# Applying the causal mask of the mLSTM chunk weights by a multiply after the exponential

### Which function is being tuned?

```python
def mlstm_chunkwise(q, k, v, i_pre, log_f):
    ...
    causal = jnp.tril(jnp.ones((L, L), dtype=bool))
    def step(carry, xs_c):
        C, n, m = carry
        qb, kb, vb, ib, fb = xs_c
        b = jnp.cumsum(fb, axis=-1)
        D = jnp.where(causal, b[..., :, None] - b[..., None, :] + ib[..., None, :], -jnp.inf)
        inter = b + m[..., None]
        m_t = jnp.maximum(inter, D.max(-1))
        w_inter = jnp.exp(inter - m_t)
        s_mat = jnp.exp(D - m_t[..., None]) * jnp.einsum('bhtd,bhsd->bhts', qb, kb)
        num = (w_inter[..., None] * jnp.einsum('bhtd,bhde->bhte', qb, C)
               + jnp.einsum('bhts,bhse->bhte', s_mat, vb))
        ...

def hybrid_layer(x, c, ...):
    h = x * (1.0 + scale[:, None, :]) + shift[:, None, :]
    proj = h @ w_in + b_in        # split into q, k, v, z / q, k, v, o, z, i, f / two merge gates
    y_sb = (stick_breaking(...) * silu(sb_z)) @ w_sb_proj
    qk = jax.nn.silu(causal_depthwise_conv(jnp.concatenate([ml_q, ml_k], -1), conv_w, conv_b))
    ...
    y_ml = (head_norm(mlstm_chunkwise(...)) * jax.nn.sigmoid(ml_o) * jax.nn.silu(ml_z)) @ w_ml_proj
    y = (jax.nn.sigmoid(g_sb) * y_sb + jax.nn.sigmoid(g_ml) * y_ml) @ w_out
    return layer_norm(alpha * x + (1.0 + gate) * y, ln_g, ln_b)
```

### What was edited?

Before, one DVE instruction takes the minimum of the exponent and 0 and adds -1e4 at the barred places. After, a `tensor_scalar` takes the minimum alone, the exponential runs unmasked, and a new DVE instruction, in slot 2 behind that slot's scans, multiplies `m_w` by a mask of ones and zeros. `chunk_scores` waits for the new instruction in place of the exponential. The constant is built from `ones`, so one memset and its count go.

```diff
--- before.py
+++ after.py
@@ -38,7 +38,6 @@
 EPS = 1e-5
 SOFT_CAP = 30.0
 EXP_CAP = 2.0 ** 62
-BARRED = -1.0e4
 
 
 OFF_SB = [0, W_SB, 2 * W_SB, 3 * W_SB]
@@ -234,7 +233,7 @@
         next_q, next_k = lt("next_q", [P, S]), lt("next_k", [P, S])
         next_v, next_g = lt("next_v", [P, S]), lt("next_g", [P, S])
         earlier = lt("earlier", [P, P])
-        barred = lt("barred", [P, P])
+        notbefore = lt("notbefore", [P, P])
         sel_all = lt("sel_all", [P, NH, P])
         tok = lt("tok", [P, NC, 4, NH])
         dec = lt("dec", [P, NC, NH])
@@ -342,7 +341,7 @@
 
         conv_acc, conv_done, conv_pad = sem("conv_acc"), sem("conv_done"), sem("conv_pad")
         conv_exp, conv_cap, conv_log, conv_sig = sem("conv_exp"), sem("conv_cap"), sem("conv_log"), sem("conv_sig")
-        w_sum, w_exp = sem("w_sum"), sem("w_exp")
+        w_sum, w_exp, w_mask = sem("w_sum"), sem("w_exp"), sem("w_mask")
         state_zero = sem("state_zero")
         var_done, rstd_ln, rstd_exp = sem("var_done"), sem("rstd_ln"), sem("rstd_exp")
         hn_done, yml_stored = sem("hn_done"), sem("yml_stored")
@@ -517,17 +516,16 @@
             g.memset(ident[:], 0.0).then_inc(consts, 1)
             g.memset(ones[:], 1.0).then_inc(consts, 1)
             g.memset(sel_all[:], 0.0).then_inc(consts, 1)
-            g.memset(barred[:], 0.0).then_inc(consts, 1)
-            pool.wait_ge(consts, 4)
+            pool.wait_ge(consts, 3)
             g.affine_select(out=ident[:], in_=ident[:], compare_op=ALU.not_equal, fill=1.0, base=0,
                             pattern=[[-1, P]], channel_multiplier=1).then_inc(consts, 1)
             g.affine_select(out=earlier[:], in_=ones[:], compare_op=ALU.is_gt, fill=0.0, base=0,
                             pattern=[[-1, P]], channel_multiplier=1).then_inc(consts, 1)
-            g.affine_select(out=barred[:], in_=barred[:], compare_op=ALU.is_ge, fill=BARRED, base=0,
+            g.affine_select(out=notbefore[:], in_=ones[:], compare_op=ALU.is_ge, fill=0.0, base=0,
                             pattern=[[1, P]], channel_multiplier=-1).then_inc(consts, 1)
             g.affine_select(out=sel_all[:], in_=sel_all[:], compare_op=ALU.not_equal, fill=1.0, base=0,
                             pattern=[[-1, NH], [0, P]], channel_multiplier=1).then_inc(consts, 1)
-            pool.wait_ge(consts, 8)
+            pool.wait_ge(consts, 7)
             g.affine_select(out=sel_all[:], in_=sel_all[:], compare_op=ALU.not_equal, fill=1.0, base=-32,
                             pattern=[[-1, NH], [0, P]], channel_multiplier=1).then_inc(consts, 1)
             pool.dma_start(r_bias[0:2 * NH, :], b_in[0, OFF_IF:OFF_GSB].rearrange("(p a) -> p a", a=1))\
@@ -624,7 +622,7 @@
                         ins.then_inc(w_first_used, 1)
 
 
-            pe.wait_ge(consts, 5)
+            pe.wait_ge(consts, 4)
             pe.wait_ge(params_in, 16 * 7)
             t.transpose(misc_ps[0][:, 0:P], prm[:], ident[:]).then_inc(m_filled[0], 1)
 
@@ -1541,9 +1539,12 @@
                 dve.wait_ge(bm_in, i * 16 + 16)
                 u = h_tok[:, 0, :].unsqueeze(2).to_broadcast((P, NC, P))
                 link(v.tensor_tensor(m_w[:], m_w[:], u, ALU.add))
-                v.scalar_tensor_tensor(out=m_w[:], in0=m_w[:], scalar=0.0,
-                                       in1=barred[:].unsqueeze(1).to_broadcast((P, NC, P)),
-                                       op0=ALU.min, op1=ALU.add).then_inc(w_sum, 1)
+                v.tensor_scalar(m_w[:], m_w[:], 0.0, None, ALU.min).then_inc(w_sum, 1)
+
+            def mask_chunk_weights(i):
+                dve.wait_ge(w_exp, i + 1)
+                v.tensor_tensor(m_w[:], m_w[:], notbefore[:].unsqueeze(1).to_broadcast((P, NC, P)), ALU.mult)\
+                    .then_inc(w_mask, 1)
 
             def weighted_keys(i):
                 for n in range(2):
@@ -1555,7 +1556,7 @@
             def chunk_scores(i, cc):
                 dve.wait_ge(m_filled[0], m_count(0, i, F_CHUNK + 2 * cc) + 1)
                 if cc == 0:
-                    dve.wait_ge(w_exp, i + 1)
+                    dve.wait_ge(w_mask, i + 1)
                 v.tensor_tensor(m_s[:], misc_ps[0][:, 0:P], m_w[:, cc], ALU.mult).then_inc(m_drained[0], 1)
                 dve.wait_ge(m_filled[1], m_count(1, i, F_CHUNK + 2 * cc) + 2)
                 v.scalar_tensor_tensor(out=m_state[:], in0=m_state[:], scalar=h_dec[:, cc:cc + 1],
@@ -1654,6 +1655,8 @@
                         gate_y(i, 0)
                     tasks(i, p0, p1, last)
                     stick_left(i, s)
+                    if s == 2:
+                        mask_chunk_weights(i)
                     if s == 3:
                         conv_silu(i, 1)
                     if s >= 4:
```

### Where does the old version spend its time?

One profiled execution on the slowest core, in us unless ns is written; L12 is line 12 of the kernel. 1 busy time (PEld: TensorE's weight loads), 2 busy tenths in 40 slices (PEclk: granted clock), 3 DMA queues, 4 the chain that ended last, 5 costly groups with the idle time before them and its releaser, 6 DMA issues.

```text
span 1011.1 us, 14217 instructions
## 1 busy us (share of the span) xinstructions
PE 949.2 (94%) x4965; PEld 761.4 (75%) x4965; DVE 597.0 (59%) x1096; ACT 456.8 (45%) x811; POOL 174.1 (17%) x146
## 2 busy tenths in 40 slices
PE   2399999999999999999999999999999999988995
PEld 2267877888878888778888778788788888866883
DVE  2854786665795655775647857544653332265666
ACT  1133466664475563656544756524742222242221
POOL 1101022322032230132320133211100000002220
PEclk9789999999999999999999999999999999999998
DMA  8702121110311102211113101115722211233232
GB/s 289 253 12 59 45 60 42 33 40 24 93 41 40 33 21 62 73 31 41 31 31 94 42 22 43 32 53 189 237 55 61 52 41 41 94 107 102 84 112 96
DMA packets 78083, 73.64 MB, mean 73 GB/s; under 512 B 4792, under 2 KB 66360, under 8 KB 78044
## 3 DMA queue, kind: packets, MB, share of 16 engines
q1 hardware_dynamic: 73116, 58.31, 19.8%
q0 software_dynamic: 2624, 8.54, 2.5%
q10 hardware_dynamic: 2304, 6.29, 1.6%
HBM read 64.59 MB, written 8.40 MB: 72 GB/s over the span
## 4 chain that ended last, share of the span: by engine, by line
PE 82%; DVE 10%; issue 3%; DMA 2%; ACT 2%; SPq 1%; POOL 0%; DVEq 0%; ACTq 0%; POOLq 0%
PE bank L620 42%; PE bank L600 9%; PE bank L602 9%; PE bank L601 9%; PE bank L733 3%; PE bank L717 3%; PE bank L706 1%; DVE m_q L1524 1%; DMA x_rows<-in_x 1%; DMA a_raw<-in_w_ada 1%; PE bank L746 1%; DVE a_acc L1297 1%; DVE m_q L1536 1%; PE bank L689 1%; PE bank L707 1%
## 5 line engine op out<-in xcount | busy, mean ns | idle before, releaser
L620 PE MATMUL bank<-hH,wH 128*128 128x512 f32 x704 | 280.9, 399 | 0.7 <-DVE wL L1311 0.7
L620 PE MATMUL bank<-hL,wH 128*128 128x512 f32 x704 | 279.0, 396 | 0.0
L620 PE MATMUL bank<-hH,wL 128*128 128x512 f32 x704 | 275.4, 391 | 0.0
L559 POOL TENSOR_TENSOR ez<-ez,rem 128x512 f32<-128x512 f32 (+3 forms) x96 | 136.0, 1435 | 411.0 <-DVE rem L1473 411.0
L1311 DVE SCALAR_TENSOR_TENSOR wL<-w_raw,wH 128x512 fp32r<-128x512 f32 (+1 forms) x122 | 90.8, 748 | 151.7 <-ACT wH L898 150.9
L620 PEld LDWEIGHTS bank<-hH,wH 128*128 128x128 f32 x704 | 132.1, 188 | 39.1 <-issue 10.7
L620 PEld LDWEIGHTS bank<-hH,wL 128*128 128x128 f32 x704 | 132.4, 188 | 27.1
L620 PEld LDWEIGHTS bank<-hL,wH 128*128 128x128 f32 x704 | 132.4, 188 | 25.3 <-issue 1.0
L898 ACT ACTIVATE wH<-w_raw 128x512 fp32r<-128x512 f32 (+1 forms) x122 | 75.4, 620 | 106.8 <-PE bank L602 76.1
L1473 DVE TENSOR_TENSOR_SCAN rem<-rem,ones 128x512 f32<-128x512 f32 (+3 forms) x96 | 88.6, 965 | 39.0 <-ACT rem L983 39.0
L970 ACT ACTIVATE ez<-bank 128x512 f32<-128x512 f32 (+3 forms) x96 | 41.8, 489 | 95.7 <-PE bank L708 95.7
(11 more groups left out here) (234 smaller groups left out, 1449.7 us busy)
## 6 DMA issues: line engine op xcount, KB each, us to landing
w_raw<-in_w_in SPq DMA_DIRECT2D x104, 256.0 KB, 2.9
a_raw<-in_w_ada SPq DMA_DIRECT2D x16, 512.0 KB, 5.0
x_rows<-in_x SPq DMA_DIRECT2D x8, 512.0 KB, 7.3
raw<-in_w_ada POOLq DMA_DIRECT2D x8, 512.0 KB, 5.9
x_in<-in_x SPq DMA_DIRECT2D x8, 512.0 KB, 4.0
out_y<-res SPq DMA_DIRECT2D x8, 512.0 KB, 2.9
raw<-in_w_out SPq DMA_DIRECT2D x10, 256.0 KB, 4.1
m_w<-bm_scratch ACTq DMA_DIRECT2D x4, 512.0 KB, 4.2
```

The source lines that it names most:

```text
L559: g.tensor_tensor(e, e, r, ALU.mult).then_inc(a_done[h], 1)
L620: ins = t.matmul(proj_ps[half][:], w, a, start=(r == 0), stop=(r == JOB_MM // 2 - 1))
```

### What were the times without the change?

| | |
|---|---|
| time, median of 3 | 1012.85 us (1012.35 to 1013.03) |
| profiled execution: time / span | 1012.85 us / 1011.1 us |
| granted TensorE clock, mean | 0.982 |
| PE busy | 949.2 us (94%) |
| DVE busy | 597.0 us (59%) |
| ACT busy | 456.8 us (45%) |
| POOL busy | 174.1 us (17%) |
| chain that ended last | PE 82%, DVE 10%, issue 3% |

### What did the forecast say?

DVE's work between the weights and m_q was the bound: 1.15 us added less 0.55 saved, less 0.1 to 0.4 from contention, likeliest 0.4 per iteration, four times 1.6 us, giving 1014.4 us, range 1012.3 to 1016.8.

### Faster or slower?

The edit cost 0.83% of the run time.

| | before | after |
|---|---|---|
| time, median (runs) | 1012.67 us (5: 1012.35 to 1013.03) | 1020.33 us (5: 1018.53 to 1023.93) |
| ratio, 95% interval | | 1.0083 (1.0069 to 1.0097) |
| profiled execution: time / span | 1012.85 / 1011.1 us | 1021.37 / 1019.6 us |
| granted TensorE clock, mean | 0.982 | 0.975 |
| DVE busy | 597.0 us | 600.2 us |

What follows compares the result with a forecast made beforehand.

Steps and rivals of the forecast that it cites:

- Where the delay acts: At PE's wait for m_q in the four iterations: the end moves by what m_q moves, 0.6 us later before contention.
- What the tensor_scalar saves: On DVE ahead of m_k: the masked minimum, 1.15 us, becomes a tensor_scalar of 0.60, saving 0.55 us.
- What contention gives back: Where POOL multiplies beside DVE's convolution: the new multiply moves the convolution partly out, giving back 0.1 to 0.4 us.
- contention stays and the multiply is slowed as well: Rival at the DVE stretch ahead of m_q: 1.2 us per iteration, 1017.6 us; no chance of its own given.
- the multiply would take the whole contention: Rival: m_q comes no later and PE keeps the 0.5 us for m_k, about 1010.8 us; no chance given.
- The slack of the exponential: Between the exponential and its first use: over ten microseconds.

### Why was the prediction too low: the delay was twice as long, and the longer stop cost clock?

The main cause: the multiply stands ahead of the last work for `m_q`, the tile that TensorE waits for once per iteration. TensorE's idle stop for `m_q` grew from 0.85 to 2.1 us, and behind it the granted clock fell to 0.50 (1.00 is full speed) in some iterations. With the multiply moved behind the instruction that completes `m_q` and all else as changed, the kernel took 1010.19 us (ratio to before 0.9976, 0.9964 to 0.9988) instead of 1020.33. So the place of the one instruction is worth 10 us, and in the later place its work costs nothing that the time shows.

- **Where the delay acts: right.** The prediction held that the end moves by what `m_q` moves, and that whatever is won ahead of it is spent waiting there. The stops for `m_k` went from 2.2 us to none, and no time was won by it; the time came back in the stop for `m_q`. That is why this stop grew by 1.27 us (0.85 to 2.12) with only 0.8 us of delay.
- **What the tensor_scalar saves: right.** 0.55 us was forecast; with the multiply out of the way, an iteration takes 0.5 us less than before (140.0 against 140.5 us).
- **What contention gives back: wrong in sign.** The prediction took 0.1 to 0.4 us off the plain difference of 0.6 us per iteration (1.15 us for the multiply less the 0.55 saved), since the multiply would push the convolution out of the stretch in which GpSimd multiplies. The multiply lost 0.77 us there (1.98 us against 1.21 alone), and GpSimd's own two instructions grew from 2.74 to 3.54 us, so that the convolution's next instruction still lost 0.70 us (1.24 against 0.54). Before, the convolution lost 0.64 us on that instruction (1.18 against 0.54) and 0.63 on the two behind it (2.17 together against 1.54). Nothing came back; 0.2 us was added: 0.77 + 0.70 - 0.64 - 0.63. The delay was 0.8 us per iteration, not 0.4, and 3.2 us in four, not 1.6. (Its own sum also slipped: 0.6 less 0.1 to 0.4 is 0.2 to 0.5, where it wrote 0.2 to 0.6.) The Trainium skill, "SBUF — State Buffer", section "SBUF: two separate sides", says that VectorE and GpSimd share a pair of ports that one of them holds for a whole instruction, where VectorE's has two inputs in SBUF or uses the two-port mode; the trace agrees in that the instructions of both grow when they overlap, VectorE's from 1.21 to 1.98 us and GpSimd's two from 2.74 to 3.54.
- **What the idle stop does to the clock: missing.** The prediction priced the delay and let TensorE run on at its old speed. In the profile after the change the clock fell to 0.50 behind two of the four stops; the iteration after the first took 144.42 us and the one after the third 142.75, against 141.31 for the undisturbed one: 3.1 + 1.4 = 4.5 us. With seven matmuls of no use put into the stop, so that TensorE was idle for 0.58 us and `m_q` came no sooner, the clock stayed at 1.00, each iteration took 141.3 us, and the kernel 1016.03 us: 3.4 us of the loss is delay (ratio 1.0034, 1.0020 to 1.0048), and the other 1020.33 - 1016.03 = 4.3 us is clock (taken in two sessions, whose medians of the kernel before agree, 1012.67 and 1012.66 us). The Trainium skill, "TensorE: Matmul & The Clock Gate", Part 1, says that TensorE's clock has two levels, 1.2 and 2.4 GHz, and follows how busy the engine has been; the runs agree, with 0.50 behind two of the four stops of 2.0 to 2.1 us and 1.00 behind stops of 0.85 and 0.58 us. The trace of the kernel before could have warned of it, though not settled it: behind the loop its clock fell after a stop of 2.98 us (0.71 and 0.86 in two stretches of 4 us) and stayed at 1.00 after one of 2.37 us.
- **The rivals.** The case "contention stays and the multiply is slowed as well" was named, at 1.2 us per iteration; contention did stay, but the delay was 0.8 us, and its 1017.6 us held no clock term either. The other way, that the multiply would take the whole contention and the kernel end at 1010.8 us, did not come: `m_q` came later. The time lies above the whole range, 1012.3 to 1016.8 us. With the clock kept up the kernel took 1016.03 us, inside that range, but with a delay of 0.8 us per iteration, above the 0.6 at most that the prediction had worked out.
- **The slack of the exponential: misread, without harm.** The prediction gave it over ten microseconds before its first use. In the changed kernel the first use is the multiply: in the first iteration the exponential ends at 142.62 us and the multiply starts at 147.75, 5.1 us later and without a wait.

In the profiled pair the spans differ by 8.5 us. Of this 4.5 us is the clock in the loop and 3.2 us the delay; the start was 1.1 us shorter (in the kernel before with the multiply added, which drops no work at the start, 1.7 us), and the stretch from the fourth head's first mLSTM matmul to the end 1.9 us longer. Most of that last term is clock again, behind a stop that the change doesn't touch. Late in the kernel TensorE waits 2.37 us for VectorE in the profiles of all five kernels, the two compared and three variants of them. In the kernel before the clock stayed at 1.00 behind it, and its next long stop ended 25.7 us later; in the other four kernels, also the two with a full clock in the loop, the clock fell there and this took 27.2 us. So neither of these two terms is put down to the change.

Left open: which of the stops of this length bring the clock down. In the changed kernel it was two of four; in the kernel before with the multiply added, with stops of 2.0 to 2.2 us as well, four of four. The five runs of the changed kernel spread from 1018.53 us, with a mean granted clock of 0.979, to 1023.93 us with 0.972, so the loss to the clock differs from run to run.

### What carries over to other kernels?

Before adding an instruction to an engine with much idle time, look for the tile that the bottleneck engine waits for next, and put the new work behind the instruction that completes it, as long as its own first reader comes later. Price a longer stop of TensorE twice, once as delay and once by the granted clock of the stretch behind it; where waits shrink in one place and grow in another, look at the longest stop and not only at their sum. Where a new VectorE instruction falls beside one of GpSimd, reckon that both grow, and don't count on it to shield its neighbours.

### What did the runs show of the hardware that was not expected?

- In the loop, a single stop of 2.0 to 2.2 us, with some 140 us of nearly unbroken matmuls around it, brought the granted clock down to 0.50 behind six of eight such stops, for 1.8 to 3.4 us of full-speed time each; behind the twelve stops for `m_q` of 0.4 to 0.9 us it stayed at 1.00. Behind one stop of 2.37 us late in the kernel it fell in four of the five kernels profiled.
- Work whose result nothing reads made the kernel faster: seven matmuls per iteration, 1.75 us, placed in the stop, took it from 1020.33 to 1016.03 us.
- The same VectorE multiply of 128x1024 took 1.98 us beside GpSimd's 128x384 multiplies and 2.28 us beside its 128x512 ones, where an add of its size took 1.21 us alone.
